# Hybrid DeltaNet block on 8 cores: a halved first weight block, decay rows by head, value tiles ending in turn, four weight blocks loaded during the recursion

## The chip, the cores and the metric

One Trainium2 chip, 8 cores, one program. Each core computes 128 of the 1024 output tokens, and no core talks to another. Engines: TensorE (PE in the profile, with its weight loads as PEld), VectorE (DVE), ScalarE (ACT), GpSimd (POOL) and the DMA queues, which SyncE (SP), ACT and POOL issue to. The metric is the device time of the slowest core, in microseconds.

## What is computed

The reference is one encoder layer in float32, cut here to what the change touches:

```python
h = rmsnorm(x, g_mix)                       # 1024 tokens x 1024 features
proj = h @ w_in                             # attention q|k|v, mixer q|k|v, z, beta, decay, gates
y_a = chunked_band_attention(q_a, k_a, v_a, rel_bias)   # 64-token chunks, each sees itself and 8 before
c = silu(causal_depthwise_conv(conv_in, conv_w))        # q_b, k_b, v_b: 4 heads of 128
beta = sigmoid(beta_raw); g = -exp(a_log) * softplus(decay_raw + dt_bias)
o_b = gated_delta_rule(q_b, k_b, v_b, g, beta)
# inside, per chunk and head: gc = cumsum(g); decay = exp(where(i >= j, gc_i - gc_j, -inf))
#   a = where(i > j, beta_i * (k k^T)_ij * decay_ij, 0); solve (I + a) u|wk = beta v | beta exp(gc) k
#   w = u - wk state;  state = exp(g_last) state + w^T kdec;  kdec = k * exp(g_last - gc)
merged = gate_a * (y_a @ w_branch_a) + gate_b * (o_b' @ w_branch_b)
x = x + merged @ w_out;  then a SwiGLU FFN, a per-layer embedding and a final RMSNorm
```

## The kernel before

**Tokens.** A core's own 128 tokens stand last in a frame of 1024 (8 tiles of 128). The mixer's state needs all tokens before the own ones, so every core projects k, v, beta and decay of the whole frame and runs the recursion over tiles itself; attention needs the last 640 tokens (the 5 value tiles va_tok). h is held in two parts, h_old (the first 384 tokens) and h_new (the last 640).

**Weights.** All weights are cut into 136 blocks of 128x1024 float32 (512 KB), block n for n in 0 to 135, and stream from HBM into slots `raw`. ACT rounds a block to fp32r (make_hi, L642), DVE subtracts for the rest (make_lo, L646), and PE multiplies three times (hi by hi, lo by hi, hi by lo). Blocks 0 to 23 go through two slots only (raw0 and raw1: block n waits for the lo of block n-2); blocks 24, 25 have a slot of their own, once, which is free when the inverse's transposed halves are final (tt_final); the next 9 take slots that the recursion frees tile by tile (R_made), and from block 35 on 11 slots turn, then 17. SP issues all of these in one queue, in the order RAW_ORDER, each after its own wait (L724 to L749); a block whose wait isn't met holds all behind it.

**The order of work** is written out by hand. Products are cut into pieces (job j, block i), pieces into steps, and STAGES gives the small stages of the mixer that stand ahead of the pieces of a step; `ahead.to(weights_by(step))` lets hi and lo run a fixed number of blocks ahead.

**Places that the change touches**, in order of time:

- Start: SP issues params, block 0, x's 8 parts (x_sb, 512 KB each), block 1, consts. ACT and DVE split block 0 whole (`ahead.to(0)`), then for each k of 8 ACT makes h_old, h_new (L843, L844) and a square (L837), DVE their lo parts (L1189, L1192) and sums of squares (L1183, L1195). PE multiplies k by k (L1583 and around it) and at the end sums the squares (L1596).
- Decay rows: PE turns the 32 columns of cumulated decay (gc_sb, rows in the order tile, head) into 32 rows of 128 (L1647), ACT stores them to HBM (gc_rows), and POOL loads the mask into gcb (L762) and adds one head's 8 rows on top, spread over all partitions, by a DMA that accumulates (L768). ACT's exponentials (L938, L940) make decay factors from gcb, DVE multiplies them into aT_all (L1329), which the triangular solve reads.
- kdec_all holds k with its decay by head, tile, feature; three heads are written by DVE in one instruction (L1324), one by ACT in eight (L956). The recursion reads it (L1602) tile by tile, and L1658 stands behind its last writer.
- Value tiles: jobs 24 to 28 (one per 128 tokens; VALUE_JOBS) take 8 blocks, i (0 to 7) outside and the five tiles inside, so all five end in the last block's two steps. ACT empties them to va_tok (L865): three at the start of the step behind, two at its end, behind `hi` and the small stages.
- Scores: `biased(u)` of DVE adds the bias to a head pair's scores (L1268) and takes the maximum (L1271). biased(0) stands in the stage "score", biased(1) after that step's lo's.

## Time and profile before

| | us |
|---|---|
| time before, median of 3 runs | 457.09 (455.37 to 457.51) |
| the profiled execution's own time | 457.78 |
| its span (slowest core, core 5) | 456.0 |
| spans of the 8 cores | 452.2, 454.6, 451.2, 453.4, 453.6, 456.0, 454.2, 453.9 |
| PE busy on core 5 | 424.3 (93%) |
| DVE, ACT busy | 345.1 (76%), 291.9 (64%) |
| bytes moved by a core's DMA engines | 85.97 MB, mean 189 GB/s |

The rows come from one profiled execution. A row of a timeline gives the start in us from the span's start, the busy us, engine, line, operation, out<-in, the count, and in brackets the idle time of its engine before it with what ended it. A row of waits gives the waiting engine and tile, what it waited for, us in total, times, longest. The lengths of matmul rows are modelled, and some matmul records are missing. The DMA issue's row gives the time of the issuing engine, not of the transfer.

### The profile page before, as it was taken

The page shows a single profiled execution, that of the slowest core. Times are in us where ns is not written, and L with a number is a line of the kernel's source. Part 1 is how long each engine was busy: PE and PEld are TensorE (multiplying, and loading weights), DVE is VectorE, ACT ScalarE, POOL GpSimd, SP SyncE. Part 2 cuts the span into 40 slices and gives each one's busy share as a digit, 9 for nine tenths or more (in the row PEclk, how much of TensorE's full clock was granted, in tenths as well). Part 3 has the DMA queues.
Part 4 walks back from the last instruction along what each step waited for, and adds up shares of the span by engine and source line. Part 5 has one row for each costly group of instructions (what it writes and reads, how often), then busy time and mean ns, then how long its engine had stood idle before and what let it go on. Part 6 is the DMA issues. An engine that isn't in the chain of part 4 may idle for free.

```text
span 456.0 us, 7476 instructions; the slowest of 8 cores (451.2 to 456.0 us)
## 1 busy us (share of the span) xinstructions
PE 424.3 (93%) x2832; PEld 374.8 (82%) x2832; DVE 345.1 (76%) x508; ACT 291.9 (64%) x493; POOL 38.1 (8%) x46
## 2 busy tenths in 40 slices
PE   1999998999999989999999989999899899999982
PEld 1988998999998879999999868886677788888862
DVE  3884757567788894347667998958988999899785
ACT  4933656774505286554346987687686986886695
POOL 0001115320000088000000000000000000000000
PEclk9999999999999979999999998999999999999997
DMA  7906265742022233165731899989799999999701
GB/s 207 329 15 151 75 89 97 121 91 66 1 75 84 73 94 102 42 191 195 226 105 48 253 318 346 340 272 330 219 336 327 346 333 323 344 338 327 265 0 47
DMA packets 27428, 85.97 MB, mean 189 GB/s; under 512 B 2656, under 2 KB 7040, under 8 KB 27392
## 3 DMA queue, kind: packets, MB, share of 16 engines
q1 hardware_dynamic: 21312, 76.43, 50.9%
q0 software_dynamic: 4736, 4.19, 6.4%
q10 hardware_dynamic: 1344, 4.87, 3.7%
q8 instruction: 22, 0.36, 0.3%
q14 instruction: 14, 0.11, 0.1%
HBM read 84.94 MB, written 0.54 MB: 187 GB/s over the span
## 4 chain that ended last, share of the span: by engine, by line
PE 45%; DVE 27%; ACT 13%; DMA 5%; issue 5%; DVEq 4%; ACTq 1%; SPq 0%
PE acc L1770 13%; PE pair_b L1770 6%; PE acc L1565 5%; DVE w L646 5%; PE four_banks L1602 4%; DVE kvb L1208 4%; DMA gcb<-gc_rows 3%; PE acc L1559 3%; PE acc L1551 2%; ACT L816 2%; DVE Y L1343 2%; DVE solved L1340 2%; ACT gcb L940 2%; PE four_banks L1810 2%; DMA x_sb<-x_t 2%
## 5 line engine op out<-in xcount | busy, mean ns | idle before, releaser
L642 ACT ACTIVATE w<-raw 128x1024 fp32r<-128x1024 f32 x62 | 63.3, 1055 | 26.5 <-DMA raw<-blocks 22.8
L646 DVE TENSOR_TENSOR w<-raw,w 128x1024 fp32r<-128x1024 f32 x62 | 73.8, 1217 | 6.1 <-ACT w L642 6.1
L646 DVE TENSOR_TENSOR wl<-raw,wl 128x1024 fp32r<-128x1024 f32 x54 | 63.4, 1218 | 4.7 <-ACT wl L642 4.6
L1565 PE MATMUL acc<-h_new,w 128*128 128x320 f32 x328 | 57.0, 326 | 0.0
L642 ACT ACTIVATE wl<-raw 128x1024 fp32r<-128x1024 f32 x54 | 53.3, 1054 | 0.1
L1565 PEld LDWEIGHTS acc<-h_new,w 128*128 128x128 f32 x328 | 52.0, 199 | 0.1
L1770 PE MATMUL acc<-wl,hT 128*128 128x512 f32 x192 | 46.9, 394 | 1.2 <-DVE wl L646 1.1
L1770 PEld LDWEIGHTS acc<-wl,hT 128*128 128x128 f32 x192 | 35.5, 188 | 10.0 <-issue 1.7
L1208 DVE SCALAR_TENSOR_TENSOR kvb<-convin,params,kvb 128x1024 f32<-128x1024 f32 x24 | 31.0, 1294 | 3.3 <-ACT kvb L892 1.5
L1565 PE MATMUL four_banks<-h_new,w 128*128 128x320 f32 x184 | 29.3, 310 | 0.0
L816 ACT ACT_TABLE_LOAD x17 | 21.8, 1283 | 9.9 <-DVE kvb L1208 8.3
L1565 PEld LDWEIGHTS four_banks<-h_new,w 128*128 128x128 f32 x184 | 27.6, 189 | 0.0
L1770 PE MATMUL acc<-w,hT 128*128 128x512 f32 x96 | 23.7, 394 | 0.5 <-DVE w L646 0.5
L1551 PE MATMUL acc<-w,h_new 128*128 128x512 f32 x84 | 23.1, 405 | 0.0
L1770 PEld LDWEIGHTS acc<-w,hT 128*128 128x128 f32 x96 | 17.9, 188 | 4.9 <-DVE w L646 0.9
L1770 PE MATMUL pair_b<-wl,hidT 128*128 128x512 f32 x84 | 21.5, 402 | 0.0
L980 ACT ACTIVATE kvb<-four_banks,rinv 128x128 f32<-128x128 f32 x32 | 9.1, 369 | 17.6 <-PE four_banks L1724 17.6
L1551 PE MATMUL acc<-h_new 128*128 128x512 f32 x72 | 19.3, 410 | 0.0
L646 DVE TENSOR_TENSOR h_new<-raw,h_new 128x1024 fp32r<-128x1024 f32 x16 | 19.1, 1217 | 0.1
L1551 PEld LDWEIGHTS acc<-w,h_new 128*128 128x128 f32 x84 | 15.8, 193 | 3.2
L1565 PE MATMUL four_banks<-h_old,w 128*128 128x384 f32 x96 | 18.0, 342 | 0.0
L1770 PEld LDWEIGHTS pair_b<-wl,hidT 128*128 128x128 f32 x84 | 15.3, 188 | 3.2
(302 smaller groups left out, 864.4 us busy)
## 6 DMA issues: line engine op xcount, KB each, us to landing
raw<-blocks SPq DMA_DIRECT2D x136, 512.0 KB, 9.1
x_sb<-x_t SPq DMA_DIRECT2D x8, 512.0 KB, 10.6
bias<-bias ACTq DMA_DIRECT2D x4, 640.0 KB, 7.4
gcb<-consts POOLq DMA_DIRECT2D x4, 512.0 KB, 7.5
gcb<-gc_rows POOLq DMA_DIRECT2D x4, 512.0 KB, 12.3
gain<-gains ACTq DMA_DIRECT2D x3, 512.0 KB, 9.3
x_res<-x_own ACTq DMA_DIRECT2D x1, 512.0 KB, 6.6
out<-out_sb SPq DMA_DIRECT2D x2, 256.0 KB, 2.2
```

What stands on the lines that cost most here:

```text
L642: nc.scalar.activation(w_part(n, 0), raw_block(n), ACT.Copy).then_inc(hi_made, 1)
L646: nc.vector.tensor_tensor(w_part(n, 1), raw_block(n), w_part(n, 0).bitcast(f32), ALU.subtract).then_inc(lo_made, 1)
L816: nc.scalar.preload_act_table_set(name)
L940: last = A(gcb[n % 2][:, t, :], gcb[n % 2][:, t, :], ACT.Exp, bias=col(c_b, t, n))
L1208: last = STT(dst, moved(buf, s), tap(f, CONV - 1 - s), dst, ALU.mult, ALU.add)
L1340: TTs(step_of, Y[:, n + 1:, n:n + 1].to_broadcast([P, rest, n]), Y[:, n:n + 1, 0:n].to_broadcast([P, rest, n]), ALU.mult)
L1343: TTs(Y[:, n + 1:, 0:n], Y[:, n + 1:, 0:n], step_of, ALU.subtract)
L1551: last = mm(bank_of(j), h_new[:, a, k, own], w_columns(n, b, part), start=(first and a + b == 0), stop=(end and a == 1))
L1559: last = mm(both, w[0], h_new[:, :, k, window(job.tokens)], start=first, stop=end)
L1565: last = mm(bank_of(j)[:, :job.width], w_part(n, a)[:, part * P:(part + 1) * P], h, start=(first and a + b == 0), stop=(end and a == 1))
L1602: last = mm(out[:, h, :], left(h), right(h), start=True, stop=True)
L1770: last = mm(out, x[a][:, k, :], w_columns(n, b, part), start=(begins and i == 0 and a + b == 0), stop=(ends and i == len(pieces) - 1 and a ...
```

## The change

1. **Start.** params go to ACT's queue. Block 0 is loaded in two halves of 256 KB, the first ahead of x's part 0 and the second behind it. ACT and DVE split half 0 ahead of the loop over k, half 1 in the loop ahead of k = 2. PE waits for half_made at k = 0, for hi_made at k = 4 (HALF), and in block 0's other passes for half_made 2 and lo_made likewise.
2. **Decay rows by head.** ACT copies the 32 columns once more, in the order head, tile (gc_by_head), PE turns those, and the add of one head reads 4 KB in a row instead of 8 pieces of 512 B.
3. **kdec_all** is laid out by tile, head, feature. DVE's write for a head has a stride of 2 KB between its tiles.
4. **Four more blocks.** Blocks 26 to 29 take slots of their own, once, as 24 and 25 do: 26 behind tt_final, 27 to 29 in kdec_all's tiles 0 to 5 as the recursion frees them two at a time (ds_ready 2, 4, 6). All later blocks take the tile slots and the turning slots four blocks later. ACT's load of the fourth bias waits for the lo of block 27.
5. **Value tiles.** In the last two blocks the order is tile by tile (`i` = 6, 7 of each), in steps of 3, 3, 2, 2 pieces. ACT empties the first three in the step in which each ends, ahead of that step's `hi`, the fourth at the start of the next step.
6. **Scores.** biased(1) stands right behind biased(0), ahead of the lo's of two blocks.

```diff
-_order += [(j, i) for i in range(KT) for j in VALUE_JOBS]
+VALUE_ORDER = [(j, i) for i in range(KT - 2) for j in VALUE_JOBS] + [(j, i) for j in VALUE_JOBS for i in (KT - 2, KT - 1)]
+_order += VALUE_ORDER
...
-ONCE_AT = (N_WIDE, N_WIDE + 1)
+ONCE_AT = tuple(range(N_WIDE, N_WIDE + 6))
+IN_LEVELS = 3
...
-                for i in range(KT):
-                    steps += [[(v, i) for v in VALUE_JOBS[:2]], [(v, i) for v in VALUE_JOBS[2:]]]
+                ends = list(itertools.accumulate([2, 3] * (KT - 2) + [3, 3, 2, 2]))
+                steps += [VALUE_ORDER[a:b] for a, b in zip([0] + ends, ends)]
...
-        kdec_all = at("kdec_all", [P, B_HEADS, TILES, P], f32, 144 * K)
+        kdec_all = at("kdec_all", [P, TILES, B_HEADS, P], f32, 144 * K)
...
-            sp.dma_start(params[:, :], params_d).then_inc(params_loaded, 16)
-            sp.dma_start(raw[0][:, :], blocks[0]).then_inc(raw_loaded[0], 16)
+            sp.dma_start(raw[0][:, half_of(0)], blocks[0][:, half_of(0)]).then_inc(half_loaded, 16)
             for k in range(KT):
                 sp.dma_start(x_sb[:, k, :], x_t[k]).then_inc(x_loaded[k], 16)
+                if k == 0:
+                    sp.dma_start(raw[0][:, half_of(1)], blocks[0][:, half_of(1)]).then_inc(raw_loaded[0], 16)
...
-                    sp.wait_ge(tt_final, ROUNDS)
+
+                    i = ONCE_AT.index(n) - IN_LEVELS
+                    if i < 0:
+                        sp.wait_ge(tt_final, ROUNDS)
+                    else:
+                        sp.wait_ge(ds_ready, 2 * i + 2)
...
-                src = gc_rows.rearrange("(t h) i -> h t i", h=B_HEADS)[h].unsqueeze(0).to_broadcast([P, TILES, P])
+                src = gc_rows.rearrange("(h t) i -> h (t i)", h=B_HEADS)[h].unsqueeze(0).to_broadcast([P, S])
...
+            act.dma_start(params[:, :], params_d).then_inc(params_loaded, 16)
...
-            ahead.to(0)
+            act.wait_ge(half_loaded, 16)
+            A(w_part(0, 0)[:, half_of(0)], raw_block(0)[:, half_of(0)], ACT.Copy).then_inc(half_made, 1)
             for k in range(KT):
+                if k == 2:
+                    act.wait_ge(raw_loaded[0], 16)
+                    A(w_part(0, 0)[:, half_of(1)], raw_block(0)[:, half_of(1)], ACT.Copy).then_inc(hi_made, 1)
+                    ahead.next = 1
...
+                        A(gc_by_head[:, :].rearrange("p (h t) -> p t h", h=B_HEADS),
+                          one[1][:, 0:MATS].rearrange("p (t h) -> p t h", h=B_HEADS), ACT.Copy)
...
+                for j in ENDED[step]:
+                    if j in VALUE_JOBS[:3]:
+                        empty(j)
                 ahead.to(weights_by(step))
...
                     if name == "score":
                         biased(0)
+                        biased(1)
...
-                if u + 1 < A_HEADS:
+                if 2 <= u + 1 < A_HEADS:
                     biased(u + 1)
...
-                        tr(pair_b[0:MATS, 0:P], gc_sb[:, :], ident).then_inc(gct_ready, 1)
+                        tr(pair_b[0:MATS, 0:P], gc_by_head[:, :], ident).then_inc(gct_ready, 1)
```

How it moves the work, at three places. **DVE at the start**, from block 0's split on; before:

```order
L646 TENSOR_TENSOR w_1_198<-raw_178,w_0_197 128x1024 [waits hi_made]
L1189 SCALAR_TENSOR_TENSOR h_old_50<-x_sb,params,h_old_49 128x384 [waits h_hi_made]
L1192 SCALAR_TENSOR_TENSOR h_new<-x_sb,params,h_new 128x640 [waits h_hi_made]
L1189 SCALAR_TENSOR_TENSOR h_old_50<-x_sb,params,h_old_49 128x384 [waits h_hi_made]
L1192 SCALAR_TENSOR_TENSOR h_new<-x_sb,params,h_new 128x640 [waits h_hi_made]
L1189 SCALAR_TENSOR_TENSOR h_old_50<-x_sb,params,h_old_49 128x384 [waits h_hi_made]
```

and now:

```order
L1210 TENSOR_TENSOR w_1_203<-raw_179,w_0_202 128x512 [waits half_made]
L1220 SCALAR_TENSOR_TENSOR h_old_50<-x_sb,params,h_old_49 128x384 [waits h_hi_made]
L1223 SCALAR_TENSOR_TENSOR h_new<-x_sb,params,h_new 128x640 [waits h_hi_made]
L1220 SCALAR_TENSOR_TENSOR h_old_50<-x_sb,params,h_old_49 128x384 [waits h_hi_made]
L1223 SCALAR_TENSOR_TENSOR h_new<-x_sb,params,h_new 128x640 [waits h_hi_made]
L1215 TENSOR_TENSOR w_1_203<-raw_179,w_0_202 128x512 [waits hi_made]
L1220 SCALAR_TENSOR_TENSOR h_old_50<-x_sb,params,h_old_49 128x384 [waits h_hi_made]
```

Half of the split now stands between the second and the third k.

**ACT at the end of the value tiles** (wo is the hi of block 14; TTc are the solve's transposed results; Ns a step of the blockwise inverse), before:

```order
L642 ACTIVATE wo_203<-raw_178 128x1024 [waits multiplied,raw_loaded0]
L946 ACTIVATE aT_all<-TTc 32x8x32 [waits tt_made]
L946 ACTIVATE aT_all<-TTc 32x8x32 x3
L865 ACTIVATE va_tok<-acc,rstd_tok 128x512 [waits multiplied]
L865 ACTIVATE va_tok<-four_banks,rstd_tok 128x512 [waits multiplied]
L865 ACTIVATE va_tok<-acc,rstd_tok 128x512 [waits multiplied]
L961 ACTIVATE Ns_87<-four_banks 32x256 [waits n32_ready]
L962 ACTIVATE Ns_87<-four_banks 32x256
L642 ACTIVATE w_0_199<-raw_179 128x1024 [waits multiplied,raw_loaded1]
L865 ACTIVATE va_tok<-four_banks,rstd_tok 128x512 [waits multiplied]
```

and now:

```order
L883 ACTIVATE va_tok<-acc,rstd_tok 128x512 [waits multiplied]
L648 ACTIVATE wo_208<-raw_179 128x1024 [waits multiplied,raw_loaded0]
L883 ACTIVATE va_tok<-four_banks,rstd_tok 128x512 [waits multiplied]
L883 ACTIVATE va_tok<-acc,rstd_tok 128x512 [waits multiplied]
L966 ACTIVATE aT_all<-TTc 32x8x32 [waits tt_made]
L966 ACTIVATE aT_all<-TTc 32x8x32 x3
L883 ACTIVATE va_tok<-four_banks,rstd_tok 128x512 [waits multiplied]
L981 ACTIVATE Ns_87<-four_banks 32x256 [waits n32_ready]
L982 ACTIVATE Ns_87<-four_banks 32x256
L648 ACTIVATE w_0_204<-raw_180 128x1024 [waits multiplied,raw_loaded1]
L883 ACTIVATE va_tok<-pair_b,rstd_tok 128x512 [waits multiplied]
```

One va_tok moved ahead of the hi of block 14, and two ahead of the copies of TTc; the fourth moved ahead of Ns.

**DVE at the first scores** (h_new here takes the hi and lo of blocks 40 and 41), before:

```order
L1268 SCALAR_TENSOR_TENSOR sc_100<-four_banks,bias 128x640 [waits bias_loaded0,sc_ready]
L1271 TENSOR_REDUCE nmax<-sc_100 128x1
L646 TENSOR_TENSOR h_new<-raw_181,h_new 128x2x512 [waits hi_made]
L646 TENSOR_TENSOR h_new<-raw_182,h_new 128x2x512 [waits hi_made]
L1268 SCALAR_TENSOR_TENSOR sc_101<-four_banks,bias 128x640 [waits bias_loaded0,sc_ready]
L1271 TENSOR_REDUCE nmax<-sc_101 128x1
```

and now:

```order
L1299 SCALAR_TENSOR_TENSOR sc_100<-four_banks,bias 128x640 [waits bias_loaded0,sc_ready]
L1302 TENSOR_REDUCE nmax<-sc_100 128x1
L1299 SCALAR_TENSOR_TENSOR sc_101<-four_banks,bias 128x640 [waits bias_loaded0,sc_ready]
L1302 TENSOR_REDUCE nmax<-sc_101 128x1
L652 TENSOR_TENSOR h_new<-raw_189,h_new 128x2x512 [waits hi_made]
L652 TENSOR_TENSOR h_new<-raw_179,h_new 128x2x512 [waits hi_made]
```

The second pair's scores moved ahead of two lo's. (The line numbers of the changed kernel are 10 to 32 higher: L1268 is L1299 there, L646 is L652, L865 is L883.)

## Rows read from the trace of the kernel before

**Rows 1.** Spans and mean granted TensorE clock, fastest and slowest

```profile
core 2: 451.2 us, clock 0.996
...
core 5: 456.0 us, clock 0.978
```

**Rows 2.** Waits of PE on core 5: us in total, times, longest

```profile
PE acc L1559 <- ACT va_tok L865: 1.8, 1, 1.8
...
PE four_banks L1615 <- DVE sc L1268: 1.3, 1, 1.3
```

**Rows 3.** Timeline of core 5, start: SP, ACT, then DVE

```profile
0.76 0.37 SPq L718 DMA_DIRECT2D params<-params  x1
...
8.76 0.61 ACT L843 ACTIVATE h_old<-x_sb,params 128x384 fp32r<-128x384 f32 x1 [1.00 <-DMA x_sb<-x_t]
...
13.76 0.62 DVE L1189 SCALAR_TENSOR_TENSOR h_old<-x_sb,params,h_old 128x384 fp32r<-128x384 f32 x1 [0.57 <-ACT h_old L843]
...
29.61 1.23 DVE L1183 TENSOR_TENSOR sq<-sq,sq 128x1024 f32<-128x1024 f32 x1
```

**Rows 4.** Page, core 5: the mask loads, KB each, median us to landing

```profile
gcb<-consts POOLq DMA_DIRECT2D x4, 512.0 KB, 7.5
```

**Rows 5.** Timeline of core 5 around the decay rows: POOL, ACT, PE

```profile
55.76 3.16 POOL L768 DMA_DIRECT2D gcb<-gc_rows  x2 [14.71 <-DMA gc_rows<-gc_t]
...
66.58 0.62 ACT L892 ACTIVATE kvb<-convin,params 128x384 f32<-128x384 f32 x1 [3.22 <-DVE convin L1227]
68.59 0.40 ACT L938 ACTIVATE dec<-gcb,neg_gc 128x128 f32<-128x128 f32 x1 [1.40 <-DMA gcb<-gc_rows]
...
72.65 2.05 PE L1668 MATMUL pair_b<-kvb 128*128 128x128 f32 x16 [1.51 <-DVE aT_all L1329]
```

**Rows 6.** DVE's tile writes on core 5, whole run: ns min/median/max

```profile
L1324 DVE TENSOR_TENSOR kdec_all<-four_banks,c_k x3: 1224/1225/1225, 63.1 to 95.0; 128x1024 f32<-128x1024 f32 x3
...
L1329 DVE TENSOR_TENSOR aT_all<-pair_b,gcb x4: 1225/1225/1225, 71.4 to 112.6; 128x1024 f32<-128x1024 f32 x4
```

**Rows 7.** Timeline of core 2, value tiles' end: ACT, then PE

```profile
157.47 1.06 ACT L642 ACTIVATE wo<-raw 128x1024 fp32r<-128x1024 f32 x1 [7.09 <-DMA raw<-blocks]
...
160.14 0.69 ACT L865 ACTIVATE va_tok<-acc,rstd_tok 128x512 f32<-128x512 f32 x1
...
166.26 1.11 PE L1704 MATMUL pair_b<-T,aT_all 64*64 64x64 f32 x16 [0.60 <-issue]
```

**Rows 8.** Timeline of core 5, ACT: the same hi of block 14

```profile
159.31 1.06 ACT L642 ACTIVATE wo<-raw 128x1024 fp32r<-128x1024 f32 x1 [6.83 <-DMA raw<-blocks]
```

**Rows 9.** Timeline of core 5, first scores: DVE

```profile
270.65 2.35 DVE L646 TENSOR_TENSOR h_new<-raw,h_new 128x1024 fp32r<-128x1024 f32 x2
272.92 0.82 DVE L1268 SCALAR_TENSOR_TENSOR sc<-four_banks,bias 128x640 f32<-128x640 f32 x1
```

**Rows 10.** Stretches: busy of PE, PEld, DVE, ACT, POOL; clock, DMA, GB/s; cores 1, 2, 5, 5

```profile
71.00:77.00 6.00, 4.22 (x23) 4.22 (x24) 5.26 (x5) 2.95 (x7) 3.85 (x4) 0.72 0.57 114
...
273.00:280.00 7.00, 6.94 (x55) 5.79 (x54) 6.74 (x10) 6.07 (x10) 0.00 (x0) 1.00 1.03 344
...
159.00:178.00 19.00, 17.20 (x255) 15.62 (x253) 16.06 (x19) 15.71 (x30) 16.59 (x16) 0.82 0.32 94
273.00:280.00 7.00, 6.16 (x39) 5.16 (x40) 6.81 (x8) 4.48 (x8) 0.00 (x0) 0.76 1.00 351
```

**Rows 11.** Waits of PE for the same two tiles: core 1, core 2

```profile
PE pair_b L1668 <- DVE aT_all L1329: 2.8, 1, 2.8
...
PE four_banks L1615 <- DVE sc L1268: 1.4, 1, 1.4
```

**Rows 12.** Core 5: ACT's last wait for a block; two late stretches

```profile
273.95 1.06 ACT L642 ACTIVATE w<-raw 128x1024 fp32r<-128x1024 f32 x1 [1.53 <-DMA raw<-blocks]
...
300.00:334.00 34.00, 30.73 (x148) 23.62 (x148) 27.97 (x36) 23.78 (x30) 0.00 (x0) 1.00 0.91 285
...
380.00:430.00 50.00, 50.00 (x225) 40.81 (x224) 43.58 (x48) 37.99 (x47) 0.00 (x0) 1.00 1.00 335
```

49 lines of the change are left out of this document (34 added, 15 removed).

## Prediction

> **What bounds the kernel now.** The spans come first: core 5 ends last at 456.0 us, core 2 first at 451.2 [rows 1], with the same work, so 4.8 us of the slowest core's time are waits and clock that another core doesn't have. The profiled execution took 457.78 us, 1.8 more than its span; it stands 0.7 above the median of 457.09. I make the sum on core 5's span, add the 1.8 and take off the 0.7.
>
> Next, PE's waits: PE is busy 424.3 of 456.0 us on core 5 (table of the profile), so it is the bound, and only what makes PE wait, or runs it slowly, is worth anything. Three waits are touched by the change: for va_tok 1.8 and for the scores 1.3 [rows 2], for aT_all 1.51 [rows 5]. The start is a fourth place (PE has nothing before x and block 0 are there). Last, the granted clock by stretch [rows 10]: on core 5 it is 0.82 of full over 159 to 178 and 0.76 over 273 to 280. The clock has two levels, 1.2 and 2.4 GHz, so these means are stretches at half rate: (1 - 0.82) x 19 = 3.4 us of clock lost in the first, (1 - 0.76) x 7 = 1.7 us in the second. Core 2 has 1.00 in the second.
>
> What a half-rate stretch costs in time can be read between two cores. From the hi of block 14 to the end core 2 takes 451.2 - 157.47 = 293.7 us [rows 1, 7], core 5 takes 456.0 - 159.31 = 296.7 [rows 1, 8]. The difference of 3.0 is the price of both stretches. The second lies in dense products and costs its 1.7 (1.6 taken, since a few small products there are not bound by the clock); the first is left with about 1.4.
>
> **Start: -0.5 (0 to -0.9).** ACT begins x's first part at 8.76, after waiting 1.00 for it [rows 3]. SP's first transfer of data now starts one issue earlier, the 0.37 of params [rows 3], and 256 KB less stand ahead of x's part 0; at 335 GB/s [rows 12] these are 0.8 us. Part 0 comes some 1.2 earlier. Part 1 has all of block 0 ahead of it as before and gains only the 0.4. Half 1's split isn't saved but moved: half of a hi (1.06 whole, as in [rows 7]) on ACT and of a lo (2.35 for two [rows 9]) on DVE come back ahead of k = 2. From k = 2 (13.76 on DVE) the loop is a chain without gaps on DVE up to the last sum of squares at 29.61 [rows 3], so what counts is how much earlier k = 2 starts there. DVE does the two first k up to 1.2 earlier, and then has some 0.65 of half 1 to do: about -0.5. The upper bound of -0.9 is that with x's part 1 no longer late; 0 is where part 1 is as late as now and half 1 comes on top of it.
>
> **Decay rows: -1.3 (0 to -1.4).** POOL issues the first add at 55.76; ACT's first exponential on it starts at 68.59 after 1.40 of idle time [rows 5], so the chain takes 12.8 us, against 7.5 for the masks [rows 4], which put the same 512 KB in rows of 4 KB with no accumulation. No row shows an accumulating transfer with 4 KB pieces, so its landing is bounded from both sides: 55.76 + 7.5 = 63.3, and 68.6 as now. ACT is free at 66.58 + 0.62 = 67.2. If the add has landed by then, ACT's idle 1.4 goes; the chain through DVE's aT_all to PE's wait of 1.51 [rows 5] is handed on one to one, and PE is ready 1.51 before. I take -1.3: all but 0.1 for hand-overs. This needs only 1.4 us off a chain that lies 5.3 above the masks' figure. The extra ACT copy of 32 columns costs 0.2, and ACT waits for other engines both before and behind it. What is late next is ACT's own conv work (L892), which ends at 67.2.
>
> On this the Trainium skill has a rule (DMA: Bandwidth & Descriptors, "Why small descriptors are slow (HBM only)"): a packet has a fixed overhead of about 3 cycles of 32 bytes, and joining pieces pays only at 256 B or less. By it 512 B pieces lose 3 of 19 cycles, so as an estimate the chain would shorten by 14% at best, from 12.8 to 11.0, landing at 66.8. The sum would be the same on core 5, with a margin of 0.4 instead of 4.
>
> **kdec_all's new layout: 0.** DVE writes aT_all, whose mats are also strided by head, in 1225 ns, and kdec_all as it lies now in 1225 ns [rows 6]. A stride between 512 B runs costs nothing there.
>
> **Value tiles: -0.6 (0 to -1.8).** PE waits 1.8 us for va_tok on core 5 [rows 2]. Core 2 shows the chain without a half-rate stretch: ACT first makes block 14's hi from 157.47 on and four copies of TTc, and empties its first tile at 160.14 [rows 7]. In the new order one va_tok stands ahead of that hi, where ACT is idle for 7.09 [rows 7], and two ahead of the TTc copies. So PE's wait at L1559 goes. But behind it PE needs Ns and then T and aT_all from ACT, and from 157.47 to the hand-over to L1704 at 166.26 [rows 7] ACT works in one piece. Its chain starts when block 14 lands, which DVE's solve decides, and in it the change removes only what moved ahead of the hi: one va_tok of 0.69, of which I take 0.6. The rest of the 1.8 turns into a wait for Ns. The end of -1.8 holds if PE were free to run ahead of that chain; 0 if the tile that is to end early ends only after block 14 has landed.
>
> **Scores: -1.3 (-1.0 to -1.4).** PE waits 1.3 for the second pair's scores [rows 2], which DVE makes at 272.92 behind 2.35 us of two lo's [rows 9]. Now they stand ahead of these. DVE is done 2.35 earlier; PE's wait of 1.3 is shorter and goes whole. The two lo's come 1.6 later (scores and maximum, 0.82 each). Queued behind them are the products of blocks 40 and 41, which PE takes only behind the scores of the next pairs; core 5's DVE is the only one that is waited for here, so this is where a new wait of up to 0.5 could stand.
>
> **The half-rate stretch behind that wait: -1.6 (0 to -1.7).** PE's wait of 1.3 for the scores is followed on core 5 by the stretch at 0.76 [rows 10]. If PE doesn't pause, I expect the clock to stay. For this speaks core 1: around its longer wait for aT_all (2.8 [rows 11]) its clock over 71 to 77 is 0.72 [rows 10]. Against it speaks core 2, which has a wait of 1.4 at the scores [rows 11] and keeps 1.00 [rows 10]. So a pause is needed and isn't enough; taking it away can only help.
>
> The Trainium skill (TensorE: Matmul & The Clock Gate, "Part 1: The HAM clock gate") says that the slow clock is the default and that activity releases it; its advice is to leave PE no idle gaps. By that rule the stretches at 72, 163 and 276 would all go with their waits; the rows above agree for core 1 and leave core 2 unexplained.
>
> **Four more blocks: 0 (+0.8 to -1.5).** They take 4 x 512 KB out of the stream's late part, at most 4 x 1.56 us of its time (512 KB at 335 GB/s). But ACT waits for a landing only once behind 250 us, 1.53 at 273.95 [rows 12], while PE waits there for DVE; and over 380 to 430 PE is busy 50.00 of 50 with DMA at 1.00 [rows 12]: the stream is at its roof, and PE isn't starved. With a core that is some 3 us earlier at 270, the blocks landing there would become a bound, and the four keep that away: this is the cover of the terms above rather than a gain. On SP's queue block 21 now stands behind some more of them, half a block's time, 0.8, late at most; its products have the recursion's small products to hide behind. ds_ready 2, 4 and 6 hold nothing that is free earlier. ACT's fourth bias waits for the lo of block 27, made long before a score needs it.
>
> **Sum.** 456.0 - 0.5 - 1.3 - 0.6 - 1.3 - 1.6 = 450.7 for core 5's span; + 1.8 = 452.5; - 0.7 = **451.8**. By the same terms core 1 (span 454.6 in the table, no late stretch, but 2.8 at aT_all) comes to about 450, so core 5 stays near the end, if not last.
>
> **The rivals.**
>
> A, all terms: 451.8, in its own range 449.5 to 453.3.
>
> B, the stretch at 159 to 178 goes too. The wait that goes stands ahead of it. Then another 1.4 [rows 8, 10]: 450.4. Against it: I expect a new wait for Ns in the same place.
>
> C, half of it. The adds give half (0.6), or the late stretch stays somewhere on the slowest core (1.6), as the maximum over 8 cores seeks out the unlucky one. 451.8 + 0.7 + 1.8 = 454.3. By the skill's rule on small descriptors this is where a core with a longer wait, as core 1, would end.
>
> D, no change. The stream of blocks is the bound behind 334 us, and what PE gains before is given back there. From 300 to 334 it moves 285 GB/s against 335 later [rows 12]: 34 x (1 - 285/335) = 5.1 us of pause, in which its slots are full. These pauses can take up the 5.3 us that PE gains, so this speaks against D; without them it would end near 456.5. The same time comes out if a half-rate stretch appears anew on the slowest core at two places.
>
> E, slower: the adds with 4 KB pieces land later. With fewer and larger pieces they could spread worse over the 16 engines, or accumulate more slowly. It would have to make the chain longer than 12.8 + 4.0 = 16.8 us, since the other terms give 4.0; if it doubled to 25.6, the first exponential would start at 81.4, 12.8 later: 457.1 - 4.0 + 12.8 = 465.9. The masks' 7.5 with the same pieces [rows 4] speaks against it. A smaller form, a few us later, ends in D.
>
> **Chances.** A 0.55, B 0.13, C 0.14, D 0.12, E 0.06. What a measurement of this kernel can tell from no change is 0.5%, 2.3 us, so all below 454.8 is faster: A, B, C, 0.82; same 0.12; slower 0.06. The range from 448.5 (B with the start, value and half-rate terms at their ends) to 454.8 (C with its margin) leaves D and E out and a little of both sides.
>
> **What would show it.** Start: the last sum of squares 0.5 earlier than 29.61, and a half split between the second and third k. Adds: no idle time ahead of the first exponential but for L892; a wait for aT_all on core 5 under 0.3. Value tiles: PE's wait for va_tok gone and a wait for Ns of about 1 in its place. Scores: no wait at L1615. Clock: 1.00 on core 5 over the stretch behind the scores. Four blocks: no ACT wait for raw at block 42. It is wrong if the adds' landing moves less than 1.4, if a lo is waited for behind the scores, or if a new half-rate stretch stands on the slowest core.

## The result, and the profile after

The changed kernel takes 456.15 us (median of 20 runs, 454.05 to 475.53) against 457.11 (455.37 to 500.63): ratio 0.9958, 95% interval 0.9939 to 0.9976. The medians are 1.0 us apart, the ratio stands for 1.9; it and all means below leave out executions in which a whole die ran at a lower clock, as that of 475.53, while medians count them. Forecast were 451.8, a gain of 5.3, and a range of 448.5 to 454.8. It missed: right in sign, but under half of the size, outside the range, and within the 0.5% that I had called no change.

The spans of the profiled execution:

```profile
core 2: 453.6 us, clock 0.989
core 3: 448.2 us, clock 0.991
...
core 5: 451.5 us, clock 0.991
```

Core 5, on which the sum was made, came out at 451.5 where 450.7 was forecast. That is in part luck: its last sum of squares starts at 31.13 instead of 29.61, later and not 0.5 earlier, and from there to block 14's hi it is 2.8 us shorter, more than the 1.3 of the adds: there the trace before had a half-rate stretch on core 5 (0.83 over 40 to 50) that has gone and that no term held. Core 2, the fastest before [rows 1], is now the slowest at 453.6, and the execution took 456.16: 2.6 lie outside the slowest span instead of 1.8.

PE's waits on that core 2:

```profile
PE acc L1622 <- ACT h_old L861: 10.4, 1, 10.4
...
PE pair_b L1752 <- ACT Ns L992: 1.4, 1, 1.4
PE four_banks L1730 <- ACT Ns L982: 1.3, 1, 1.3
...
PE four_banks L1654 <- DVE sc L1299: 1.0, 1, 1.0
```

The waits for va_tok [rows 2] and for aT_all [rows 5, 11] are gone from all 8 cores. All 8 now wait 1.2 to 1.6 for Ns at L1730, and five of them 1.4 to 1.9 for Ns again at L1752; the wait for the scores is now 1.0 to 1.1, at a later set of scores, instead of going. The first row is the start: 10.4 us, against 7.3 to 7.7 on the cores that start early. ACT there, on core 1 and then on core 2:

```profile
0.76 0.41 ACTq L842 DMA_DIRECT2D params<-params  x1
...
5.04 0.20 ACT L845 ACTIVATE rate<-params 128x4 f32<-128x4 f32 x1 [2.56 <-DMA params<-params]
...
5.30 0.61 ACT L853 ACTIVATE w<-raw 128x512 fp32r<-128x512 f32 x1
6.80 0.61 ACT L861 ACTIVATE h_old<-x_sb,params 128x384 fp32r<-128x384 f32 x1 [0.89 <-DMA x_sb<-x_t]
```

```profile
7.77 0.21 ACT L845 ACTIVATE rate<-params 128x4 f32<-128x4 f32 x1 [5.28 <-DMA params<-params]
...
8.03 0.61 ACT L853 ACTIVATE w<-raw 128x512 fp32r<-128x512 f32 x1
9.62 0.61 ACT L861 ACTIVATE h_old<-x_sb,params 128x384 fp32r<-128x384 f32 x1 [0.99 <-DMA x_sb<-x_t]
```

Before, all cores used x's first part at 7.85 to 8.82 (8.76 in [rows 3]). Now the cores 0, 1, 3, 4, 6 do so at 6.5 to 7.0, and 2, 5, 7 at 9.4 to 9.7, never two of one pair of neighbours (2 and 3, 4 and 5, 6 and 7). params, in a queue of their own, land with the large transfers and not ahead of them.

The adds, on the page of the profile and on core 5's ACT (they answer to [rows 4, 5]):

```profile
gcb<-consts POOLq DMA_DIRECT2D x4, 512.0 KB, 5.2
gcb<-gc_rows POOLq DMA_DIRECT2D x4, 512.0 KB, 6.1
```

```profile
67.22 0.62 ACT L910 ACTIVATE kvb<-convin,params 128x384 f32<-128x384 f32 x1 [2.08 <-DVE convin L1258]
67.75 0.39 ACT L958 ACTIVATE dec<-gcb,neg_gc 128x128 f32<-128x128 f32 x1
```

On the pages the adds' median from issue to landing fell from 12.3 to 6.1, and the first exponential stands right behind ACT's conv work, as forecast. By the rule of the Trainium skill (DMA: Bandwidth & Descriptors, "Why small descriptors are slow (HBM only)") the prediction had estimated 14% off; the traces show half off, so for these accumulating adds the rule does not hold. Not all of it is the pieces, though: the mask loads, whose pieces are as before, fell from 7.5 to 5.2 as well.

The granted clock at the value tiles, cores 1 and 3 of the changed kernel, and for core 3 once more from 155 on:

```profile
164.00:186.00 22.00, 20.08 (x336) 18.76 (x329) 9.43 (x17) 13.73 (x30) 11.31 (x14) 0.92 0.26 85
...
164.00:186.00 22.00, 21.79 (x369) 20.21 (x368) 10.74 (x21) 14.92 (x31) 11.46 (x15) 1.00 0.26 86
...
155.00:186.00 31.00, 29.27 (x479) 26.96 (x478) 19.34 (x28) 22.64 (x46) 19.30 (x20) 0.94 0.27 87
```

Six cores have 0.92 over 164 to 186, 1.8 us of clock lost. The other two are no exception: over 155 to 186 all eight show 0.94, since on cores 3 and 6 the stretch starts ahead of 164. In the trace before, three of eight had one there (0.89 each, 3.4 us lost). Behind the scores all eight show 1.00 (three had 0.84 over 273 to 284 before).

Two more places count that the prediction, made on core 5, did not price. Five cores of the trace before had 0.72 over 71 to 77 (1.7 us lost), behind a wait for aT_all of 2.1 to 2.8; the three with waits of 1.0 to 1.5 had 1.00, and so have all eight now. And over 40 to 50 cores 2 and 6 of the changed kernel lose 1.7 us (before: one core), though PE waits for nothing there. Core 2, the clock and what PE does, the products of 8 columns in the middle:

```profile
40.00:50.00 10.00, 10.00 (x63) 9.70 (x62) 8.09 (x21) 3.13 (x10) 2.04 (x2) 0.83 0.57 160
```

```profile
37.27 4.73 PE L1602 MATMUL four_banks<-h_old,w 128*128 128x384 f32 x24
41.98 1.92 PE L1676 MATMUL four_banks<-consts,bd_rows 16*128 16x8 f32 x16
43.76 0.45 PE L1678 MATMUL four_banks<-consts,rstd 8*128 8x8 f32 x5
44.14 5.32 PE L1602 MATMUL acc<-h_new,w 128*128 128x320 f32 x24
```

### The profile page after: what moved, and what is told of

Same layout as the page of the kernel before. It is cut to its first block, busy times and chain, and to the rows that moved or that the text cites. A ratio compares the mean times of both kernels' runs of the same rounds, so it can differ in the third digit from the quotient of the medians.

```text
span 453.6 us, 7484 instructions; the slowest of 8 cores (448.2 to 453.6 us)
## 1 busy us (share of the span) xinstructions
PE 421.4 (93%) x2832; PEld 371.9 (82%) x2832; DVE 344.9 (76%) x509; ACT 291.3 (64%) x495; POOL 35.2 (8%) x46
## 4 chain that ended last, share of the span: by engine, by line
PE 49%; DVE 26%; ACT 12%; DVEq 5%; issue 4%; DMA 3%; ACTq 1%; SPq 0%
PE acc L1809 13%; PE acc L1602 7%; PE pair_b L1809 7%; DVE w L652 5%; PE four_banks L1641 4%; DVE kvb L1239 4%; PE four_banks L1602 3%; DVE Y L1374 2%; DVE solved L1371 2%; ACT gcb L960 2%; PE acc L1596 2%; ACT L828 2%; DMA x_sb<-x_t 2%; DVE h_new L652 2%; PE four_banks L1849 2%
## 5 line engine op out<-in xcount | busy, mean ns | idle before, releaser
L648 ACT ACTIVATE w<-raw 128x1024 fp32r<-128x1024 f32 x61 | 62.2, 1054 | 24.8 <-DMA raw<-blocks 20.9
L652 DVE TENSOR_TENSOR w<-raw,w 128x1024 fp32r<-128x1024 f32 x61 | 72.7, 1220 | 2.4 <-ACT w L648 2.4
L652 DVE TENSOR_TENSOR wl<-raw,wl 128x1024 fp32r<-128x1024 f32 x54 | 63.4, 1218 | 4.8 <-ACT wl L648 4.6
L1602 PE MATMUL four_banks<-h_new,w 128*128 128x320 f32 x184 | 29.3, 309 | 0.0
L1588 PE MATMUL acc<-w,h_new 128*128 128x512 f32 x84 | 22.1, 396 | 0.0
L652 DVE TENSOR_TENSOR h_new<-raw,h_new 128x1024 fp32r<-128x1024 f32 x16 | 19.0, 1217 | 0.1
L1602 PE MATMUL acc<-h_old,w 128*128 128x384 f32 x88 | 17.9, 345 | 0.2 <-DVE h_new L1223 0.2
## 6 DMA issues: line engine op xcount, KB each, us to landing
x_sb<-x_t SPq DMA_DIRECT2D x8, 512.0 KB, 10.5
```

The costliest lines, as they stand in the source:

```text
L648: nc.scalar.activation(w_part(n, 0), raw_block(n), ACT.Copy).then_inc(hi_made, 1)
L652: nc.vector.tensor_tensor(w_part(n, 1), raw_block(n), w_part(n, 0).bitcast(f32), ALU.subtract).then_inc(lo_made, 1)
L1588: last = mm(bank_of(j), h_new[:, a, k, own], w_columns(n, b, part), start=(first and a + b == 0), stop=(end and a == 1))
L1602: last = mm(bank_of(j)[:, :job.width], w_part(n, a)[:, part * P:(part + 1) * P], h, start=(first and a + b == 0), stop=(end and a == 1))
```

## The experiments

One execution's slowest core says little here, as [rows 1] and the spans above show. So I read four numbers of every execution: the mean of the 8 spans, the slowest span, what lies outside it, and the clock lost, which is (1 - granted clock) x span in the mean of the 8 cores. A mean over 10 to 20 executions has a standard error of 0.1 to 0.2 us (up to 0.6 for the slowest span). A microsecond of lost clock costs less than one: in the prediction 3.4 lost made 1.4, and 1.7 made 1.6.

| kernel | mean span | slowest | outside | clock lost | median time |
|---|---|---|---|---|---|
| before (12 executions) | 453.13 | 456.41 | 1.80 | 5.7 | 458.27 |
| changed (20) | 451.08 | 453.37 | 2.58 | 4.3 | 456.15 |
| changed, once more (12) | 451.15 | 453.64 | 2.60 | 4.4 | 456.22 |
| params on SP's queue | 451.86 | 454.48 | 2.58 | 5.0 | 457.30 |
| value order undone | 451.64 | 455.08 | 2.79 | 5.2 | 457.81 |
| decay rows undone | 451.71 | 453.84 | 2.67 | 4.4 | 456.42 |
| scores undone | 452.07 | 454.05 | 2.70 | 5.0 | 456.86 |
| two blocks only | 451.27 | 453.13 | 2.97 | 4.5 | 456.09 |
| start undone | 451.50 | 453.56 | 1.81 | 4.4 | 455.44 |
| start undone, params on ACT's queue | 450.80, 450.67 | 452.96, 452.53 | 1.82 | 4.2, 3.9 | 454.75, 454.33 |

Of the 2.05 us between the first two rows up to 1.4 are clock no longer lost; span less clock lost fell by 0.6.

### The kernel before, again

> The kernel before, once more, for its spans by core in a dozen executions and a second trace. If what the first trace showed is typical: mean of the 8 cores' spans about 453.6, slowest core 455 to 456, PE waits 1.0 to 2.8 for aT_all on all cores, and the time outside the slowest core's span is 1.8. If that trace was an unlucky draw: the slowest core's span is nearer 454.6 and 2.5 lie outside it, as with the changed kernel (2.58), and some or all cores show no wait for aT_all.

458.27 us, ratio 0.9987 (0.995 to 1.0025) to the other runs of it. Neither expectation as a whole: 1.80 lie outside in every execution (1.77 to 1.84), but the waits for aT_all stand on three cores only (2.5, 2.3 and 0.9), against all eight in the first trace. No core has a half-rate stretch behind the scores. Over 71 to 77 two cores have one, those with the waits of 2.5 and 2.3. Its slow cores are slow elsewhere; the spans of four and the clock of core 1 over the same stretch as above:

```profile
core 1: 458.8 us, clock 0.973
core 2: 450.4 us, clock 0.989
...
core 4: 455.3 us, clock 0.977
...
core 6: 457.0 us, clock 0.977
```

```profile
164.00:186.00 22.00, 22.00 (x270) 20.38 (x270) 11.68 (x16) 12.76 (x26) 15.60 (x17) 0.61 0.24 74
```

(1 - 0.61) x 22 = 8.6 us of clock were lost there. Of 96 spans 14 are above 455; of the changed kernel's 240 none.

### The start

Params back on SP's queue, halves kept:

```diff
+            sp.dma_start(params[:, :], params_d).then_inc(params_loaded, 16)
             sp.dma_start(raw[0][:, half_of(0)], blocks[0][:, half_of(0)]).then_inc(half_loaded, 16)
...
-            act.dma_start(params[:, :], params_d).then_inc(params_loaded, 16)
```

> The changed kernel, with params first on SP's queue again. Theory S (the start): on ACT's queue params land beside block 0 and x, at 7.7 us on some cores, and hold ACT's first work and with it the whole loop over k; which cores these are changes from run to run, and since the slowest of 8 counts, nearly every execution has one. Then here params land at 2 to 3 us on all 8 cores, x's first part is used at about 7.0 on all, the final sum of squares starts at 29.5 to 30.2 on all (before the change 30.5 to 32.0), and the time falls by 1.0 to 2.5 us against the changed kernel: about 454.3. Rival: the late cores are late because of x itself and not because of params (contention between cores); then some cores still have x's first part at over 9 us and the time stays at 456.

457.3 us, ratio to before 0.9963 (0.9932 to 0.9995); the mean span is 0.8 above the changed kernel's. Theory S fell: params land early, but x's first part is still used at 7.2 to 10.5. The late cores are late because of x. And the move of params, which I had taken for one issue of 0.4, gains 0.8 in the mean span. Where is only in part seen: the last sum of squares starts at 29.9 here (mean of the 8 cores of a trace, as in what follows), and at 29.4 and 29.6 in the changed kernel; up to 0.7 of the 0.8 is clock lost.

The whole start of the kernel before, in the changed kernel:

```diff
+            sp.dma_start(params[:, :], params_d).then_inc(params_loaded, 16)
+            sp.dma_start(raw[0][:, :], blocks[0]).then_inc(raw_loaded[0], 16)
...
+            ahead.to(0)
             for k in range(KT):
-                if k == 2:
...
```

> The changed kernel with the start of the kernel before (params, block 0 whole, x, all in SP's queue; split whole ahead of the loop). Theory P: with block 0 in halves and params on another queue, each pair of neighbouring cores splits into an early one (x's first part used at 6.5 to 7.2) and a late one (9.4 to 10.3), while it is 7.9 to 8.8 on all cores before; the mean is the same, and the late cores decide. Then here x's first part is used at 7.9 to 8.8 on all cores, the mean span stays within 0.4 of 451.1 and the slowest core's falls from 453.4 by about 1, and the time with it. Rival: halves gain 0.5 on all cores; then the mean rises by 0.5 and the time too.

455.44 us, 0.9944 (0.9915 to 0.9973). The mean span rises by 0.42, near the 0.5 of the sum. But the sum's place for it, the last sum of squares, doesn't show it: 29.6 here, 29.4 and 29.6 in the changed kernel, 29.4 and 29.3 in the kernel before. What the 0.42 is made of stays open. But theory P fell: the slowest span stays (453.56 to 453.37), and x's first part is used at 7.1 to 11.1 here too. What changes is what no trace row shows: 1.81 outside the slowest span instead of 2.58. The new start gives 0.4 and takes 0.8.

The same with params alone on ACT's queue:

```diff
-            sp.dma_start(params[:, :], params_d).then_inc(params_loaded, 16)
...
+            act.dma_start(params[:, :], params_d).then_inc(params_loaded, 16)
             log_exp()
...
```

> The changed kernel with the start of the kernel before, but for params, which stay on ACT's queue: block 0 is loaded and split whole. Theory Q: at the start the move of params gains, not the halves. With halves and params on SP the mean span was 451.9, whole and params on SP 451.5, halves and params on ACT's queue 451.1. Then here it is 450.7, the 1.8 outside the slowest core's span stay (they come with the halves: 2.6 with them, 1.8 without), and the time is about 454.8, 1.1 under the changed kernel. Rival: both together are needed; then the mean is 451.5 as with the whole start undone.

454.75 us, 0.9937 (0.9915 to 0.9959), as theory Q had it, but from five executions; so it was run once more, beside the changed kernel:

> The changed kernel once more, beside the next one on the same chip. Mean span 451.1, slowest 453.4, 2.6 outside, 455.9 to 456.2.

> The changed kernel with block 0 whole and params on ACT's queue, as in the run of 454.75, beside the changed kernel on the same chip. If that run was no draw of luck: mean span 450.8, 1.8 outside, 454.7, about 1.2 under the changed kernel, faster than it clear of the scatter.

On that chip the changed kernel took 456.22, 0.996 (0.9938 to 0.9983) to before, and this one 454.33, 0.9913 (0.9884 to 0.9942). It is the fastest of all: five of its six executions (453.84 to 455.25) lie below all eleven of the changed kernel's (454.96 to 457.66). All of the start's gain is in the move of params; the halves only cost, 0.3 to 0.4 in the mean span (the last sum of squares starts at 29.3 and 29.2 without them) and the 0.8 outside.

Which part of the halves costs the 0.8 was asked by three more, each with params on SP's queue: the load alone in two halves; the work alone divided; the load around x's part 0 with the work whole.

```diff
-            sp.dma_start(raw[0][:, :], blocks[0]).then_inc(raw_loaded[0], 16)
+            sp.dma_start(raw[0][:, half_of(0)], blocks[0][:, half_of(0)]).then_inc(half_loaded, 16)
+            sp.dma_start(raw[0][:, half_of(1)], blocks[0][:, half_of(1)]).then_inc(raw_loaded[0], 16)
...
```

> The changed kernel with the start of the kernel before (params on SP's queue, split whole), but block 0 loaded as two halves of 256 KB, both ahead of x. It tells where the 0.8 us outside the slowest core's span come from. If from the load in halves (rows of 2 KB instead of 4 KB, or one transfer more): 2.4 to 3 outside here. If from ACT's and DVE's work being split, or from x's part 0 between the halves: 1.8 here. The mean span is 451.5 in both cases, with 0.3 to either side.

```diff
...
-            act.wait_ge(half_loaded, 16)
+            act.wait_ge(raw_loaded[0], 16)
             A(w_part(0, 0)[:, half_of(0)], raw_block(0)[:, half_of(0)], ACT.Copy).then_inc(half_made, 1)
```

> The changed kernel with params and block 0 whole in SP's queue as before the change, but ACT's and DVE's split of block 0 still in two halves, the second ahead of k = 2. If the 0.8 us more outside the slowest core's span come from the divided work, 2.4 to 3 lie outside here; if they come from x's part 0 being loaded between two halves, 1.8. Mean span: with the split divided I expect 0.3 less than with the start undone (451.5), since the first products need half the split.

```diff
                 sp.dma_start(x_sb[:, k, :], x_t[k]).then_inc(x_loaded[k], 16)
+                if k == 0:
+                    sp.dma_start(raw[0][:, half_of(1)], blocks[0][:, half_of(1)]).then_inc(raw_loaded[0], 16)
...
```

> The changed kernel with params on SP's queue, block 0 loaded in two halves around x's part 0, and split whole ahead of the loop. If loading around x makes the 0.8 us outside the slowest core's span, 2.4 to 3 here; else 1.8. Mean span: half 1 comes behind x's part 0, so the split waits for both, 0.3 to 0.8 more than with the start undone (451.5).

Outside lay 1.79 (1.76 to 1.81), 2.50 (1.93 to 3.2) and 1.83 (1.79 to 1.85); mean spans 451.81, 451.60 and 452.45, medians 455.47, 456.39 and 456.69. So it is the divided work of ACT, DVE and PE that costs it, and neither transfer: the nine kernels with divided work have 1.9 to 3.5 outside, the six without 1.7 to 1.9. How, stays open: none of the spans' rows covers that time. The mean spans came out above what was expected, or at its upper end; loading around x's part 0 with whole work costs most, 0.9 more than with the start undone.

### The value tiles

```diff
-VALUE_ORDER = [(j, i) for i in range(KT - 2) for j in VALUE_JOBS] + [(j, i) for j in VALUE_JOBS for i in (KT - 2, KT - 1)]
+VALUE_ORDER = [(j, i) for i in range(KT) for j in VALUE_JOBS]
...
-                for j in ENDED[step]:
-                    if j in VALUE_JOBS[:3]:
-                        empty(j)
...
```

> The changed kernel with the value tiles' order of the kernel before (block by block over all five tiles, steps of 2 and 3, the three tiles emptied at the start of the step behind). Theory V: the new order gains the 0.6 us of one va_tok between block 14's hi and L1704's counterpart, but its two waits for Ns (1.3 and 1.4 to 1.9) put PE at half rate behind them in more cores, 17.2 instead of 14.4 us up to the recursion's first product, which takes the gain back and more; undone, the stretch from block 14's hi to the recursion's first product is 23.7 us on most cores instead of 25.5, and the time falls by 0 to 1 us. Rival: the half-rate stretch falls where it wants, whatever the order; then it is found on as many cores, and the time rises by 0.6.

457.81 us, 0.9991 (0.9957 to 1.0026). Theory V fell for the time: undone, the mean span rises by 0.56, by the size of the 0.6 in the sum. But it is not that 0.6, and that the two agree is luck. The one va_tok taken out of ACT's chain shows as forecast up to L1743: from block 14's hi the chain takes 9.6 us in the mean of the 8 cores with the old order, 8.7 and 9.1 in the two traces of the changed kernel. Behind it this is given back: to the recursion's first product it takes 24.4 against 24.9 and 24.6, the way V said, since over 155 to 186 all 16 profiled cores of the changed kernel have a half-rate stretch, and only five of the eight here. The rise of the mean span goes with the clock: 5.2 us lost against 4.3, while span less clock lost is 0.3 lower with the old order. It comes with rare long stretches. 9 of the 96 spans are above 455, as 14 of 96 were before, and the time goes with these: five of the twelve executions took over 458.9, none of the changed kernel's 30 over 457.7. The new order makes such spans rare and does not rule them out: the other kernels that have it show 13 in 1000, one of 456.7 with params on SP's queue. Either order has a wait of PE here; with the old one the half-rate stretch behind it is missing on some cores and now and then loses 8.6 us of clock, with the new one it is always there and mostly short. What decides its length is open.

ACT and then PE on core 2 of the changed kernel show the new waits:

```profile
162.46 0.69 ACT L883 ACTIVATE va_tok<-four_banks,rstd_tok 128x512 f32<-128x512 f32 x1
163.17 0.37 ACT L981 ACTIVATE Ns<-four_banks 32x256 f32<-32x256 f32 x1
163.55 0.38 ACT L982 ACTIVATE Ns<-four_banks 32x256 f32<-32x256 f32 x1
...
169.35 1.06 ACT L648 ACTIVATE w<-raw 128x1024 fp32r<-128x1024 f32 x1 [2.49 <-DMA raw<-blocks]
```

```profile
164.07 0.18 PE L1730 MATMUL four_banks<-aT_all,Ns 32*32 32x32 f32 x1 [1.33 <-ACT Ns L982]
166.95 1.11 PE L1743 MATMUL pair_b<-T,aT_all 64*64 64x64 f32 x16 [0.23 <-issue]
172.02 1.14 PE L1752 MATMUL pair_b<-aT_all,Ns 64*64 64x64 f32 x16 [1.38 <-ACT Ns L992]
```

The fourth tile (162.46) stands ahead of Ns. Moved behind it and the next hi, in the kernel with params alone moved:

```diff
+                for j in ENDED[step - 2] if step > 1 else ():
+                    if j == VALUE_JOBS[3]:
+                        empty(j)
...
```

> The kernel of the run beside it (params alone moved), with the fourth value tile emptied behind Ns and the next hi rather than ahead of Ns. PE waits 1.2 to 2.0 for Ns in every core of the changed kernel, and ACT makes it right behind that tile (0.69). Theory: PE's first wait for Ns gets 0.6 shorter and the mean span falls by 0.6. Rival: what gains at Ns is lost again at the next step that ACT makes, since its chain is whole up to there; no change.

455.5 us, 0.9954 (0.9933 to 0.9975). PE's first wait for Ns, 1.1 to 1.5 without the move, fell to 0.4 to 0.7, and the mean span stayed (450.92 against 450.80 and 450.67). The rival held: from block 14's hi to L1743 it is ACT that works without a pause, and a PE wait within does not set the time.

### The decay rows

```diff
-                src = gc_rows.rearrange("(h t) i -> h (t i)", h=B_HEADS)[h].unsqueeze(0).to_broadcast([P, S])
+                src = gc_rows.rearrange("(t h) i -> h t i", h=B_HEADS)[h].unsqueeze(0).to_broadcast([P, TILES, P])
...
```

> The changed kernel with the decay rows stored by tile and head as in the kernel before (8 pieces of 512 B for each add). Theory G: the adds land 12 to 13 us behind their issue instead of 6.1, PE's wait at the first pair of transposes (1.0 to 2.8) comes back, and the time rises by 1.0 to 2.0 us. Rival: with the start changed the adds are hidden anyway or the half-rate stretch moves; then the time stays within 0.5.

456.42 us, 0.9952 (0.9924 to 0.998), the mean span up by 0.63. Its adds took 9.4 us on its page (and its masks 5.3, as in the changed kernel) and 10.8 on core 2:

```profile
gcb<-gc_rows POOLq DMA_DIRECT2D x4, 512.0 KB, 10.8
```

In that trace they landed ahead of the end of ACT's conv work (65.4 to 69.2) on every core, and no core waited. Core by core the medians of adds in 512 B pieces lie between 8.5 and 12.9 in the three traces that have them, those in 4 KB pieces between 5.8 and 7.5 in all others. So theory G's 12 to 13 and its rise of the time by 1.0 to 2.0 did not come; the time rose by 0.3, as its rival had it, and the mean span by 0.6. The wait of [rows 5] is there in some executions and not in others. That the waits of other executions make up the 0.6 is argued, not shown, and fits badly with the profiled execution: no core waited in it, and its mean span is 451.8 all the same. What its trace does show is 0.2: from the first exponential to DVE's last aT_all it takes 44.0 us, as both traces of the kernel before do, and 43.8 in every trace with 4 KB pieces.

### The scores

```diff
                         biased(0)
-                        biased(1)
...
-                if 2 <= u + 1 < A_HEADS:
+                if u + 1 < A_HEADS:
```

> The changed kernel with the second head's scores behind the lo's of blocks 40 and 41 again. Theory: DVE is the bound between the first scores and the turned outputs, so moving one of its jobs ahead of two others only moves PE's wait (from 1.4 at the second to 1.1 at the fourth); undone, the mean span of the 8 cores rises by 0.3 from 451.1. Rival (the forecast): it rises by 1.3, and by more on cores where a half-rate stretch comes back behind the wait.

456.86 us, 0.9979 (0.9962 to 0.9997). The mean span rises by 0.99, nearer to the rival than to the theory; one of its eight profiled cores has the half-rate stretch behind the wait. From DVE's first scores to the last hT on ACT a core without it takes 163.8, against 163.5 in the changed kernel (core 0: 430.06 - 266.56) and 165.4 with the stretch (core 5 before: 434.45 - 269.00). These make 0.3 for the wait and 1.6 for a stretch, which 3 of 8, 0 of 8 and 1 of 8 cores had: some 0.3 in the mean. The clock says what the rest may be: up to 0.7 of the 0.99 is clock lost (5.0 against 4.3), and the remainder is the wait's 0.3. In this run's trace six of eight cores have the half-rate stretch over 40 to 50, against two and four in the changed kernel's. The edit doesn't touch that place, so some of the 0.99 is a draw and not the scores; how much can't be told from one trace.

Why the wait gave 0.3 and not 1.3 is seen on core 0 of the changed kernel, DVE and then PE:

```profile
269.85 4.62 DVE L652 TENSOR_TENSOR h_new<-raw,h_new 128x1024 fp32r<-128x1024 f32 x4
274.39 0.82 DVE L1299 SCALAR_TENSOR_TENSOR sc<-four_banks,bias 128x640 f32<-128x640 f32 x1
...
277.17 0.82 DVE L1299 SCALAR_TENSOR_TENSOR sc<-four_banks,bias 128x640 f32<-128x640 f32 x1
```

```profile
278.04 1.92 PE L1654 MATMUL four_banks<-ka,qa 64*128 64x128 f32 x20 [1.06 <-DVE sc L1299]
```

Four lo's now stand in a row, and PE waits for the fourth head's scores. Two runs moved scores forward again, first the third head's, then the third's and fourth's (this is the second's edit):

```diff
-                if 2 <= u + 1 < A_HEADS:
+                if u < 2:
+                    biased(u + 2)
+                elif 4 <= u + 1 < A_HEADS:
                     biased(u + 1)
```

> The changed kernel, with the third head's scores taken by DVE ahead of the lo's of blocks 42 and 43 rather than behind them. Theory B: the wait that the change took from the second scores came back at the third set, since DVE now has four lo's in a row (4.6 us) ahead of the third head's scores, and PE waits 1.06 for these. Here that wait goes; the time from the first scores to hT falls by 1.0 (from 163.5 to 162.5 on each core). Rival: DVE's work in this stretch is the bound whatever its order; then PE waits as long at a later set of scores or for a lo, and the stretch stays at 163.5.

> The changed kernel with the third head's scores ahead of the lo's of blocks 42 and 43 and the fourth head's ahead of that of block 44. The run with the third alone left PE's wait of 1.05 where it was, since PE waits for the fourth (its banks are reused by heads 4 and 5). Theory B2: with both moved DVE is done with the fourth 1.2 earlier and the wait goes; from the first scores to hT 162.5 instead of 163.5, and each core's span falls by 1.0. Rival: DVE has no slack in this stretch and PE waits elsewhere; then 163.5 stays.

456.1 and 456.57 us (0.995 and 0.9951, both with intervals of 0.992 to 0.998); mean spans 451.33 and 451.09. With the third alone the wait stayed at 1.05. With both it went, and PE then waits for the outputs (core 0):

```profile
PE four_banks L1851 <- DVE y_tok L1450: 0.6, 1, 0.6
```

The stretch took 163.5 in both. From the first scores on (266.56) DVE works for some 25 us without idle time, and its order hands PE's wait from one product to the next; where the 0.45 between 1.05 and 0.6 went is open.

### The four blocks

```diff
-ONCE_AT = tuple(range(N_WIDE, N_WIDE + 6))
+ONCE_AT = tuple(range(N_WIDE, N_WIDE + 2))
```

> The changed kernel with two blocks loaded once (24 and 25) as in the kernel before, instead of six. My forecast held the four more at nothing by themselves but as cover for the rest. Theory: ACT waits for the landings of some of blocks 38 to 43 again, up to 1.5 us in all, and PE is held by 0 to 1 us; the span changes by 0 to +1. Rival: no cover is needed; no change within 0.3 in the mean span.

456.09 us, 0.9957 (0.9927 to 0.9987), mean span +0.19. On core 5 ACT waits 0.74 for a block at 271.49; with six blocks it waits for none there, but 4.69 instead of 3.91 for the block at 213.6 and 2.98 for one at 221.66, hidden behind the recursion, whose products with kdec_all take 60.0 us from the first to the last either way. Theory and rival are not told apart by 0.19, about one standard error.

## Why the prediction was wrong, step by step

- **The time outside the slowest span: the step that failed outright.** "456.0 ... + 1.8" carried the 1.8 over as a constant. It is one for the kernel before (1.77 to 1.84), and 1.9 to 3.3 in the changed kernel. That takes back 0.8: the slowest span fell by 3.0 (456.41 to 453.37), the time by 2.3 in the mean.
- **Making the sum on core 5 of one trace.** It had three half-rate stretches, of which I priced two, and stood 2.4 above the mean of its execution (453.6), and I took stretches and waits off it as if the slowest core had to be the same one. "Core 5 stays near the end" was wrong. The slowest core stands 3.3 above the mean in the kernel before, 2.3 and 2.5 in the changed one, another core from execution to execution. In the mean of 8 cores the change gives 453.13 - 451.08 = 2.05, against 5.3 forecast for one.
- **Start, -0.5:** measured -0.4 in the mean span, with the wrong reason: 0.7 to 0.8 is what moving params to the other queue gains, and the halves give part of it back. The sign named for it, the last sum of squares 0.5 earlier, did not come (29.4 and 29.6 in the mean, 29.4 and 29.3 before). The size is luck.
- **Decay rows, -1.3:** the mechanism is right (landing halved, ACT's conv work next), the size wrong: -0.6. All 8 cores waited in the first trace of the kernel before, 3 in the second, none with this part undone. The half-rate stretch behind the longer waits, on 7 of the 16 cores, was no term, as core 5 had none.
- **kdec_all, 0, and four blocks, 0:** borne out as far as one can see. DVE's writes of kdec_all take 1225 ns each as before, and no run undoes that layout alone; two blocks alone cost 0.19, about one standard error.
- **Value tiles, -0.6:** measured -0.56, and that is luck. ACT's chain up to L1743 got shorter as forecast, with the wait for Ns where it was forecast, but the gain is lost in the stretch behind it. What is measured is that long half-rate stretches became rare, which the prediction doesn't have. Rival B expected the stretch to go. It came on all eight cores and became short.
- **Scores, -1.3, and the stretch behind them, -1.6:** together 0.99 at most, where 2.9 was forecast: the largest miss of the sum. The wait is worth 0.3. The stretch costs 1.6 where it stands, but it stands on 4 of 24 cores, and one wait of 1.3 became one of 1.1 on the fourth head. I had named a new wait of "up to 0.5"; I had not followed DVE's queue up to the next scores that free banks, where all four lo's stand together.

The undone parts add up to 0.42 + 0.56 + 0.63 + 0.99 + 0.19 = 2.8, against 2.05 for the whole: they overlap, and the errors of six means are in it. Rival D had the time, within 0.5%, and not the cause: the stream of blocks held nothing back. Its second form, half-rate stretches anew on the slowest core, is nearer: core 2 of the changed kernel has two, over 40 to 50 and behind the value tiles, and had none before. E did not come: the adds landed early. C named the right reason, the slowest of 8 cores finding the unlucky place; its 454.3 adds 0.7 and 1.8 where its own terms, 0.6 and 1.6, make 454.0.

On the clock, the rule of the Trainium skill (TensorE: Matmul & The Clock Gate, "Part 1: The HAM clock gate") would have the stretches go with their waits. Behind the scores and behind aT_all they did, on all 16 profiled cores of the changed kernel, though its later wait of 1.1 for scores is still there. At the value tiles a wait of another form stayed, and so did a stretch. That agrees with the rule; the stretch over 40 to 50, where PE has no wait but products of 8 columns, shows that to have no idle gaps was not enough here.

## What to carry to other kernels

With several cores, don't take a sum off the slowest core of one trace: what is rare there and random elsewhere (a half-rate stretch, a late transfer) will fall on another core, so price it by how many cores show it, and measure by the mean span of many executions. When one part undone moves that mean, look whether it is the clock lost that moved, and where: a term that comes out at its forecast size can be another effect. Before a wait of the bound engine is booked as a gain, ask who else works without a pause in that stretch; where the releaser's engine is full, the wait only moves to the next product. And look at the time outside the spans, too.

## What the runs showed of the hardware

- Accumulating adds of 512 KB took 8.5 to 12.9 us from issue to landing in pieces of 512 B (median of a core's four) and 5.8 to 7.5 in pieces of 4 KB.
- With block 0 and x requested by all cores at once, neighbouring cores split in many kernels into an early one and a late one in their first use of x, up to 4 us apart (7.1 and 11.1 with the start undone). In the kernel before they are 7.4 to 8.8. What decides it is open.
- Dividing one activation and one subtraction in two, each with its semaphore, added 0.1 to 1.7 us outside the slowest core's span, another amount in each execution.
- The same wait of PE, 1.4 to 1.7 us for va_tok, is followed by half-rate stretches that lose 3.4 us of clock, 8.6, or by none. Behind waits for aT_all of 2.1 to 2.8 us one stood on all 7 cores, behind waits of 0.9 to 1.5 on none of 4.
- PE can fall to half rate without a wait: over 40 to 50 us 2 and 4 of 8 cores of the changed kernel have a granted clock of 0.83, behind 21 products of 8 columns.
